# A state space mixer's decay sums: made per group on TensorE, or once with a spread over partitions by DMA

## The chip, the cores and the metric

The kernel runs on one core of a Trainium2 chip. The metric is the device time of one execution in microseconds (us). It works through semaphores that are written by hand: each engine has a program of its own, in order, and waits for counts that the others raise.

## The reference

Two layers over 512 prompt tokens and 8 sample tokens, float32, width 1024. Layer 0 is attention and gated linear attention with an MLP; layer 1 is the state space mixer, which the change touches, with another MLP. The mixer has 32 heads of 64 channels in 8 groups of 4, state 128, chunks of 128 tokens:

```python
cum = jnp.cumsum((dt * a_neg).reshape(bsz, n, q_len, n_g, hpg), axis=2)
seg = jnp.exp(jnp.where(causal, cum_t[..., :, None] - cum_t[..., None, :], -jnp.inf))
cb = jnp.einsum('bntgk,bnsgk->bngts', cm, bm)
y_intra = jnp.einsum('bngts,bngjts,bnsgjp->bntgjp', cb, seg, xdt)
to_end = jnp.exp(cum[:, :, -1:] - cum)
u = jnp.einsum('bnsgk,bnsgj,bnsgjp->nbgjpk', bm, to_end, xdt)
# state: h_t = exp(dt_t A) h_{t-1} + dt_t x_t B_t^T
y_inter = jnp.einsum('bntgk,nbgjpk,bntgj->bntgjp', cm, s_start, jnp.exp(cum))
```

A sample token takes one step of the recurrence: its state (64 x 128 for each head) is scaled by its decay, dt x B^T is added, and the product with C is its output.

## The kernel before

Activations lie with channels on partitions and the 520 tokens along the row. Weights come as units of 8 blocks of 128x128 (512 KB) through a ring of 8 slots, loaded by SyncE. A unit is 16 products (8 blocks by two halves of 260 tokens).

The mixer stage runs over 8 groups, from about 922 to 1441 us of the profile. `mix` (L1953 on VectorE, L1363 on ScalarE), `ssd_mix` (L1047 on TensorE) and `states` (L461 on GpSimd) do group g, and between its steps, to fill the time, TensorE projects the six units of group g+1 (`project(0)` to `project(5)`), while ScalarE and VectorE take them through the causal convolution (`conv_in`, `taps`, `conv_tanh`, `finish`). Groups 1 to 6 are three turns of a hardware loop with two groups each; 0 and 7 stand outside, and group 7 multiplies the first output units instead of a next group's.

The order of TensorE within a group: `ssd_tokens` (L944) turns B and x of the group and three sample vectors to token rows, and sums the decay logs of one group in small products (L951, L952, L953; the x part, L959, needs the banks that the preceding group's norm leaves at `ystd`, L1401 and L1403). Then `project(0)`, half the outer products B x^T of the samples (`sample_outer`, L963, contraction over 8 rows), `ssd_cb` (L975), `project(1)`, the other half, `ssd_spread` (L983) for heads 2 and 3, `project(2)`, heads 0 and 1, `project(3)` with the 16 sample outputs between its products (`sample_y`, L998), `ssd_intra` (L1013), `project(4)`, `ssd_inter`, `project(5)` and `ssd_norm`. `ssd_spread` puts the running sum of a head, over all source partitions alike, into PSUM, by a product of broadcast decay logs with a triangle.

VectorE subtracts from that, for each of the 4 chunks of a head, the source's own sum and takes the minimum with 0 (`differences`, L1980). ScalarE makes from it the decays of the outputs (`efeat`, L1384) and the exponential of `seg` (L1385), VectorE multiplies by `cbm` (L2013). For the samples GpSimd builds `sxdiag` in the space of `seg` (L468) and scales the states `ss0` (L477); VectorE adds the outer products from PSUM (`step_states`, L1972), one half ahead of `taps(nxt, 1 - d, 0)`, one behind `taps(nxt, 1 - d, 1)`. `prepare` (L1879) copies a group's steps and decay logs. The waits on `ssm_stepped` and `seg_ready` in `sample_y` and `ssd_intra` are those by which TensorE depends on all this.

ScalarE's table load stands at L1399 for the root, and at L1371 for the exponentials behind it. GpSimd's queue carries `ssm0` (1 MB a group, first in `states`), the new states (1 MB, L480) and `pssm` (L482).

## Time and profile before

| | |
|---|---|
| median of 3 runs | 1935.43 us (1935.29 to 1935.89) |
| the profiled execution | 1935.07 us, of which the span of the trace is 1933.3 |
| TensorE (PE) busy | 1856.6 us, 96% of the span |
| VectorE (DVE) busy | 1065.1 us, 55% |
| ScalarE (ACT) busy | 354.3 us, 18% |
| GpSimd (POOL) busy | 147.2 us, 8% |
| DMA | 227.43 MB, mean 118 GB/s |
| chain that ended last | PE 87%, DVE 7%, DMA 2%, ACT 2% |

The trace is one execution. PE is TensorE's matmul, DVE VectorE, ACT ScalarE, POOL GpSimd. A float32 product shows as two records (x32 is a unit of 16), and records of neighbours overlap a little, so the time of a block is read from its start to the start of the next. Idle time of an engine matters where the engine at the bound waits for it.

### The profile page before, as it was taken

How to read it: one execution, taken by the hardware profiler on the slowest of the kernel's cores; microseconds unless marked ns; L12 is line 12 of the kernel's file. 1: busy time of each engine (PE TensorE's matmuls, PEld its weight loads, DVE VectorE, ACT ScalarE, POOL GpSimd, SP SyncE). 2: the span in 40 equal slices, each digit the busy share in tenths (PEclk: the TensorE clock that was granted, in tenths of full speed). 3: DMA queues.
4: the chain of work that ended last, by engine and by line, in shares of the span. 5: the costliest groups of instructions: out<-in, count | busy, mean ns of one | idle time of the engine just before them, and what ended most of it. 6: DMA issues, size and time to landing. Idle time of an engine off the chain costs nothing.

```text
span 1933.3 us, 23888 instructions
## 1 busy us (share of the span) xinstructions
PE 1856.6 (96%) x8882; PEld 1562.0 (81%) x8882; DVE 1065.1 (55%) x2013; ACT 354.3 (18%) x856; POOL 147.2 (8%) x188
## 2 busy tenths in 40 slices
PE   7999989998999999989999999999999999999995
PEld 5776688776888888878888878888888888888884
DVE  4443753537544454555687778778643544445454
ACT  2322001111220032011222222322110121012100
POOL 0000220000000000000111011101100000000001
PEclk9999959788999999998999999999999999999997
DMA  7111531004545756541123212221303342343221
GB/s 248 58 55 56 174 120 44 24 17 164 223 176 217 267 192 238 195 154 54 49 97 102 91 44 101 95 82 57 112 34 130 110 153 92 146 169 149 88 87 44
DMA packets 47586, 227.43 MB, mean 118 GB/s; under 512 B 7080, under 2 KB 10168, under 8 KB 44416
## 3 DMA queue, kind: packets, MB, share of 16 engines
q1 hardware_dynamic: 37312, 123.74, 18.8%
q0 software_dynamic: 10032, 102.30, 13.8%
q8 instruction: 61, 1.00, 0.2%
q14 instruction: 37, 0.30, 0.1%
q10 hardware_dynamic: 144, 0.09, 0.0%
HBM read 210.78 MB, written 82.40 MB: 152 GB/s over the span
## 4 chain that ended last, share of the span: by engine, by line
PE 87%; DVE 7%; DMA 2%; ACT 2%; issue 2%; POOL 0%; DVEq 0%; SPq 0%; ACTq 0%
PE bank L904 40%; PE bank L517 30%; PE bank L1095 2%; PE bank L994 2%; PE bank L659 1%; PE bank L972 1%; PE bank L1023 1%; PE bank L619 1%; PE bank L603 1%; PE bank L1007 1%; DVE rstd L1435 1%; PE bank L1028 1%; DMA ring<-units 1%; DMA gath<-cache_v 1%; PE bank L1037 1%
## 5 line engine op out<-in xcount | busy, mean ns | idle before, releaser
L517 PE MATMUL bank<-hn,ring 128*128 128x260 f32 x2304 | 553.6, 393 | 5.5 <-DVE hn L1453 4.5
L517 PEld LDWEIGHTS bank<-hn,ring 128*128 128x128 f32 x2304 | 434.1, 194 | 77.0 <-issue 14.3
L904 PE MATMUL bank<-hid,ring 128*128 128x260 f32 x1024 | 231.0, 382 | 0.0
L904 PEld LDWEIGHTS bank<-hid,ring 128*128 128x128 f32 x1024 | 194.6, 190 | 29.9
L904 PE MATMUL bank<-hid,ssum 128*128 128x260 f32 x768 | 174.2, 382 | 0.0
L904 PEld LDWEIGHTS bank<-hid,ssum 128*128 128x128 f32 x768 | 145.9, 190 | 22.4
L904 PE MATMUL bank<-hn,ring 128*128 128x260 f32 x512 | 124.9, 387 | 2.8 <-DVE hnt L1712 2.8
L904 PE MATMUL bank<-hnt,ring 128*128 128x260 f32 x512 | 123.2, 383 | 0.0
L1732 DVE TENSOR_TENSOR u<-bank,p1c 128x260 f32<-128x260 f32 x48 | 20.6, 429 | 184.7 <-PE bank L904 183.1
L904 PE MATMUL bank<-hnt,ssum 128*128 128x260 f32 x512 | 118.9, 385 | 1.8 <-DVE hid L1741 1.8
L904 PEld LDWEIGHTS bank<-hn,ring 128*128 128x128 f32 x512 | 98.3, 192 | 18.6 <-DVE hnt L1712 3.2
L904 PEld LDWEIGHTS bank<-hnt,ssum 128*128 128x128 f32 x512 | 97.9, 191 | 17.5 <-DVE hid L1741 2.2
L904 PEld LDWEIGHTS bank<-hnt,ring 128*128 128x128 f32 x512 | 97.6, 191 | 15.1
L1737 DVE TENSOR_TENSOR u<-bank,u 128x260 f32<-128x260 f32 x48 | 20.6, 429 | 123.0 <-PE bank L904 122.8
L1296 ACT ACTIVATE hid<-hid 128x260 f32<-128x260 f32 x96 | 40.3, 420 | 258.0 <-DVE hid L1738 178.3
L517 PE MATMUL bank<-mixT,ring 128*128 128x260 f32 x224 | 65.7, 459 | 9.9 <-DVE h L1684 9.9
L1898 DVE SCALAR_TENSOR_TENSOR conv<-xe,pg,conv 128x512 f32<-128x512 f32 x96 | 72.2, 752 | 3.4
L1143 ACT ACTIVATE hn<-h 128x520 f32<-128x520 f32 x40 | 25.0, 635 | 262.9 <-DVE h L1768 153.4
L517 PEld LDWEIGHTS bank<-mixT,ring 128*128 128x128 f32 x224 | 50.8, 231 | 25.6 <-DVE h L1684 12.4
L1308 ACT ACTIVATE p1c<-bank 128x260 f32<-128x260 f32 x48 | 18.6, 387 | 244.9 <-PE bank L904 244.9
L904 PE MATMUL bank<-hn,ssum 128*128 128x260 f32 x256 | 61.3, 382 | 0.0
L517 PE MATMUL bank<-yout,ring 128*128 128x260 f32 x256 | 58.1, 391 | 2.4 <-DVE h L1684 2.4
(338 smaller groups left out, 2340.1 us busy)
## 6 DMA issues: line engine op xcount, KB each, us to landing
ring<-units SPq DMA_DIRECT2D x224, 512.0 KB, 4.1
ss<-ssm POOLq DMA_DIRECT2D x8, 1024.0 KB, 5.8
out_ssm<-ss POOLq DMA_DIRECT2D x8, 1024.0 KB, 5.8
out_win_k<-cache_k POOLq DMA_DIRECT2D x8, 1022.0 KB, 8.8
out_win_v<-cache_v POOLq DMA_DIRECT2D x8, 1022.0 KB, 6.4
gath<-cache_k POOLq DMA_DIRECT2D x24, 256.0 KB, 3.8
gath<-cache_v POOLq DMA_DIRECT2D x24, 256.0 KB, 3.7
h<-xT SPq DMA_DIRECT2D x4, 520.0 KB, 5.3
```

The source lines that it names most:

```text
L517: x = mm(half(n), ring[:, s, k], src[:, first + k, cols], start=start and k == blocks[0], stop=last and k == blocks[-1])
L603: mm(B[4 + j][:, 0:(j + 1) * P], qr[rows, j * P:(j + 1) * P], kr[rows, 0:(j + 1) * P], start=True, stop=True).then_inc(sem("scored"), 1)
L619: mm(B[7][AD * e:AD * e + AD, kt * P:TP], vtok[:, kt, AD * e:AD * e + AD], pt[:, PT_AT[kt]:PT_AT[kt] + TP - kt * P], start=kt == 0, stop=k ...
L659: x = mm(out[:, hp, b, :], gath[:, n % SLOTS, i, hp * P:(hp + 1) * P], spt[:, i, b * AH + 2 * hp:b * AH + 2 * hp + 2], start=b == 0 and hp ...
L904: x = mm(bank[:, 0:LO], weight(m, w, q % (DC // 2)), operand(m, q), start=q == 0 and m not in (2, 3), stop=q == every - 1, skip_group_chec ...
L994: x = mm(B[4 + j][:, t * P:(t + 1) * P], dag[:, d, t, j:j + 1].to_broadcast((P, P)), tri[:], start=True, stop=True)
L1095: x = mm(bank(n), ring[:, w, k], yout[:, part * DC + k, cols], start=part == 0 and k == 0, stop=part == 1 and k == DC - 3, skip_group_chec ...
L1143: run(hn[:, k], h[:, k], ACT.Square).then_inc(squares, 1)
L1296: ins = run(out, src, ACT.Relu)
L1732: do(V.tensor_tensor(u2[:], B[5][:, 0:LO], p1c[:], ALU.add), "banks_read")
L1737: do(V.tensor_tensor(u3[:], B[7][:, 0:LO], u2[:], ALU.add), "banks_read")
L1898: cdo(V.scalar_tensor_tensor(out, xe[:, j, tap:tap + TP], pg[:, d, 4 * j + tap:4 * j + tap + 1], out, ALU.mult, ALU.add), "taps_done" if t ...
```

## The change

- Decay sums are made once, ahead of group 0. TensorE makes, for all 32 heads, running sums with heads on partitions (`cums_summed`, 4 products into B[4]) and, into B[6], running sums with tokens on partitions, chunk sums and the samples' decay logs (3 products). ScalarE and VectorE put them into a table `tab` (steps, sums, exponentials of chunk sums, of what is left to the chunk's end, of the samples). TensorE waits for `tab_ready` before group 0. A group copies its part to `tabg`; the copies in `prepare`, the small products and three small exponentials go.
- The sums with heads on partitions are written to a DRAM scratch `cums`; per group GpSimd's queue loads four rows of it, spread over all 128 partitions, into `seg` (1 MB). `ssd_spread` and `differences` go.
- ScalarE computes from it the `efeat` exponentials, then, by Relu with scale -1 and the own sum as bias, the bounded difference, 4 per head, and the exponential with scale -1.
- The samples' `sxdt` (8 x 256) is written to a DRAM scratch `sxs` and loaded again, spread over 128 partitions, as `xb` (1 MB). VectorE's `step_states` multiplies it by the column of B of each sample and adds: 8 scalar_tensor_tensor of 128x256 instead of 4 additions of 128x512 from PSUM. Both halves now stand behind `taps(nxt, 1 - d, 1)`. `sample_outer`, `sxdiag` and one of the three sample transpositions go.
- `ssm0` is loaded behind `cums`, and the wait for `ssm_out` moves from the end of `states` to just before that load.
- The scratch tiles of the step sizes (`dtmp`) are laid over the later part of `yout`.

The diff, cut: removed lines stand in the functions above, and are shown here only where the order is what matters.

```diff
+F_DT, F_CUM, F_DEC, F_END, F_SAMPLE = (CJ * i for i in (0, NT + 1, 2 * NT + 1, 3 * NT + 1, 4 * NT + 1))
+TAB = F_SAMPLE + CJ * NB
...
+        late_yout = flat(yout[:])[:, 2 * T:]
+        many = (NT + 1) * CH_ALL
+        dtmp = late_yout[:, 0:9 * many].rearrange("p (i t k) -> p i t k", i=9, t=NT + 1)
+        dts = dtmp[:, 7:9]
+        sad = late_yout[0:NB, 9 * many:9 * many + NB * CH_ALL].rearrange("k (b h) -> k b h", b=NB)
+        cumrows = late_yout[0:CH_ALL, 9 * many + NB * CH_ALL:9 * many + NB * CH_ALL + TP]
+        xb = sb("xb", [P, NB, CJ * CHD], stack=c)
         c.close()
+        cums = nc.dram_tensor("cums", (CH_ALL, TP), F32, kind="Internal").ap()
+        sxs = nc.dram_tensor("sxs", (CG, NB * GW), F32, kind="Internal").ap()
...
                 if g:
                     pool.wait_ge(sem("y_intra"), g)
+                else:
+                    pool.wait_ge(sem("tab_begun"), 1)
+                    pool.dma_start(cums, cumrows).then_inc(sem("rows_out"), 16)
+                    pool.wait_ge(sem("rows_out"), 16)
+                pool.dma_start(flat(seg[:]), cums[CJ * g:CJ * g + CJ].rearrange("j t -> (j t)").unsqueeze(0)
+                               .to_broadcast((P, CJ * TP))).then_inc(sem("cums_in"), 16)
+                if g:
+                    pool.wait_ge(sem("ssm_out"), g * 16)
+                pool.dma_start(flat(ss0[:]), A["ssm0"][g]).then_inc(sem("ssm_in"), 16)
                 pool.wait_ge(sem("sxdt_ready"), g + 1)
+                pool.dma_start(sxs[g].rearrange("(b c) -> b c", b=NB), flat(sxdt[:])).then_inc(sem("rows_out"), 16)
+                pool.wait_ge(sem("rows_out"), g * 16 + 32)
+                if g:
+                    pool.wait_ge(sem("ssm_stepped"), g * 2)
+                pool.dma_start(flat(xb[:]), sxs[g].unsqueeze(0).to_broadcast((P, NB * GW))).then_inc(
+                    sem("sx_in"), 16)
                 pool.wait_ge(sem("ssm_in"), g * 16 + 16)
                 for half in (slice(0, NB // 2), slice(NB // 2, NB)):
                     s = ss0[:, half].rearrange("p b j q -> p (b j) q")
+                    sample = F_SAMPLE + CJ * half.start
+                    decays = tab[:, g, sample:sample + CJ * NB // 2].unsqueeze(2)
                     nc.gpsimd.tensor_tensor(s, s, decays.to_broadcast((P, NB // 2 * CJ, CHD)), ALU.mult).then_inc(
                         sem("ssm_decayed"), 1)
                 pool.wait_ge(sem("ssm_read"), g + 1)
                 pool.dma_start(A["ssm1"][g], flat(ss0[:])).then_inc(sem("ssm_out"), 16)
                 pool.wait_ge(sem("states_kept"), g + 1)
                 pool.dma_start(A["pssm"][g], flat(pssm[:])).then_inc(sem("pssm_out"), 16)
...
+                for i in range(2):
+                    x = pe.transpose(B[7][0:NB, i * P:(i + 1) * P], conv[:, d, i, TP:T], ident[:])
...
                     pe.wait_ge(sem("y_read"), g)
                 ssd_tokens(g, d)
                 project(0)
-                sample_outer(g, 0)
                 ssd_cb(g, d)
                 project(1)
-                sample_outer(g, 1)
-                ssd_spread(g, d, (2, 3))
                 project(2)
-                ssd_spread(g, d, (0, 1))
                 project(3, sample_y(g, d, products))
...
+            pe.wait_ge(sem("dt_folded"), 2)
+            for t in range(NT):
+                x = mm(B[4][0:CH_ALL, t * P:(t + 1) * P], dts[:, 1, t], tri[:], start=True, stop=True)
+            x.then_inc(sem("cums_summed"), 1)
+            mm(B[6][:, 0:NT * CH_ALL], tri[:], flat(dts[:, 1, 0:NT]), start=True, stop=True)
+            mm(B[6][:, NT * CH_ALL:2 * NT * CH_ALL], ones, flat(dts[:, 1, 0:NT]), start=True, stop=True)
+            mm(B[6][:, 2 * NT * CH_ALL:512], ones[0:NB], flat(sad), start=True, stop=True).then_inc(
+                sem("cums_summed"), 1)
+            pe.wait_ge(sem("tab_ready"), 1)
             ssd_mix(0, 0, lambda j, between=None: ssd_project(1, j, between))
...
                 if nxt is not None:
                     conv_in(nxt, 0)
                     conv_tanh(nxt, 1 - d, 0)
                     conv_in(nxt, 1)
                     conv_tanh(nxt, 1 - d, 1)
+                act.wait_ge(sem("ssamp_read"), g + 1)
+                act.wait_ge(sem("cums_in"), g * 16 + 16)
+                for j in range(CJ):
                     rows = slice(CHD * (j % 2), CHD * (j % 2) + CHD)
+                    run(efeat[rows, j // 2, :], flat(seg[:, j])[rows, P:TP], ACT.Exp).then_inc(
+                        sem("decays_featured"), 1)
+                act.wait_ge(sem("decays_featured"), g * 4 + 4)
+                def bounded(j):
+                    for t in range(NT):
+                        own = F_CUM + CJ * t + j
+                        ins = run(seg[:, j, t], seg[:, j, t], ACT.Relu, scale=-1.0, bias=tabg[:, own:own + 1])
+                    ins.then_inc(sem("seg_bounded"), 1)
+                heads = (2, 3, 0, 1)
+                bounded(heads[0])
+                for i, j in enumerate(heads):
+                    if i + 1 < CJ:
+                        bounded(heads[i + 1])
+                    act.wait_ge(sem("seg_bounded"), g * 4 + (i + 1))
+                    run(flat(seg[:, j]), flat(seg[:, j]), ACT.Exp, scale=-1.0).then_inc(sem("seg_expd"), 1)
                     if i == 1 and nxt is not None:
...
+            act.wait_ge(sem("cums_summed"), 1)
+            run(cumrows, B[4][0:CH_ALL, :], ACT.Copy).then_inc(sem("tab_begun"), 1)
+            act.wait_ge(sem("cums_summed"), 2)
+            by_chunk = lambda first, count: B[6][:, first:first + count * CH_ALL].rearrange(
+                "p (t g j) -> p g t j", t=count, g=CG)
+            by_group = lambda first, count: tab[:, :, first:first + count * CJ].rearrange(
+                "p g (t j) -> p g t j", j=CJ)
+            run(by_group(F_DEC, NT), by_chunk(NT * CH_ALL, NT), ACT.Exp).then_inc(sem("tab_begun"), 1)
+            run(by_group(F_SAMPLE, NB), by_chunk(2 * NT * CH_ALL, NB), ACT.Exp).then_inc(sem("tab_begun"), 1)
+            act.wait_ge(sem("dt_folded"), 3)
+            run(by_group(F_END, NT), by_group(F_END, NT), ACT.Exp).then_inc(sem("tab_ready"), 1)
...
+            do(V.tensor_tensor(sad, dts[0:NB, 1, NT].unsqueeze(1).to_broadcast((NB, NB, CH_ALL)),
+                               deltac[:].unsqueeze(2).to_broadcast((NB, NB, CH_ALL)), ALU.mult), "dt_folded")
...
+                    dve.wait_ge(sem("rows_out"), g * 16 + 16)
+                mdo(V.tensor_copy(tabg[:], tab[:, g]))
+                steps = tabg[:, F_DT:F_CUM].rearrange("p (t j) -> p t j", j=CJ)
+                decays = tabg[:, F_DEC:F_END].rearrange("p (t j) -> p t j", j=CJ)
+                toend = tabg[:, F_END:F_SAMPLE].rearrange("p (t j) -> p t j", j=CJ)
+                mdo(V.tensor_copy(flat(ssamp[:]), B[7][0:NB, 0:2 * P]), "ssamp_read")
+                mdo(V.tensor_tensor(sxdt[:], ssamp[:].rearrange("b i (j q) -> b (i j) q", j=2),
+                                    steps[0:NB, NT].unsqueeze(2).to_broadcast((NB, CJ, CHD)), ALU.mult),
                     "sxdt_ready")
                 dve.wait_ge(sem("x_turned"), g + 1)
...
                 def step_states(half):
+                    if half == 0:
+                        dve.wait_ge(sem("sx_in"), g * 16 + 16)
...
+                    for b in range(4 * half, 4 * half + 4):
+                        s = flat(ss0[:, b])
+                        mdo(V.scalar_tensor_tensor(s, xb[:, b], conv[:, d, 2, TP + b:TP + b + 1], s, ALU.mult,
+                                                   ALU.add), "ssm_stepped" if b % 4 == 3 else None)
                 for i in range(2):
                     mdo(V.tensor_scalar(yT[:, i], conv[:, d, i], pg[:, d, 20 + i:21 + i], None, ALU.mult))
                 if nxt is not None:
                     prepare(nxt, 1 - d)
                     taps(nxt, 1 - d, 0)
...
                     finish(nxt, 1 - d, 0)
                     taps(nxt, 1 - d, 1)
+                step_states(0)
                 step_states(1)
-                for i, j in enumerate((2, 3)):
-                    dve.wait_ge(sem("decays_spread"), g * 4 + (i + 1))
-                    differences(j)
                 if nxt is not None:
                     finish(nxt, 1 - d, 1)
                     taps(nxt, 1 - d, 2)
...
             gate(0, 0, 1)
+            by_group = lambda first, count: tab[:, :, first:first + count * CJ].rearrange(
+                "p g (t j) -> p g t j", j=CJ)
+            do(V.tensor_copy(by_group(F_DT, NT + 1), dts[:, 0].rearrange("p t (g j) -> p g t j", g=CG)))
+            dve.wait_ge(sem("tab_begun"), 3)
+            sums = lambda i: B[6][:, i * NT * CH_ALL:(i + 1) * NT * CH_ALL].rearrange(
+                "p (t g j) -> p g t j", t=NT, g=CG)
+            do(V.tensor_copy(by_group(F_CUM, NT), sums(0)))
+            do(V.tensor_tensor(by_group(F_END, NT), sums(1), by_group(F_CUM, NT), ALU.subtract), "dt_folded")
+            dve.wait_ge(sem("tab_ready"), 1)
```

## Rows read from the trace of the kernel before

**Rows 1.** Stretches, group 1: length, busy us of PE, PEld, DVE, ACT, POOL; clock, DMA.

```profile
985.90:1049.80 63.90, 63.59 (x352) 53.92 (x351) 50.32 (x91) 16.75 (x41) 9.43 (x6) 1.00 0.25 85
```

**Rows 2.** The timeline of PE in group 1: start us, us, line, operation, idle before.

```profile
987.75 1.09 PE L959 MATMUL bank<-ident,conv 128*128 128x128 f32 x8 [0.31 <-ACT ystd L1401]
988.68 7.18 PE L517 MATMUL bank<-hn,ring 128*128 128x260 f32 x32
995.79 1.98 PE L972 MATMUL bank<-seg,ssamp 8*128 8x512 f32 x4
997.70 1.16 PE L979 MATMUL bank<-conv 128*128 128x128 f32 x8
...
1007.71 2.05 PE L994 MATMUL bank<-tri,dag 128*128 128x128 f32 x16
1009.60 7.18 PE L517 MATMUL bank<-hn,ring 128*128 128x260 f32 x32
1016.61 1.95 PE L994 MATMUL bank<-tri,dag 128*128 128x128 f32 x16
...
1029.08 2.57 PE L1023 MATMUL bank<-seg,xdt 128*64 128x128 f32 x32
```

**Rows 3.** The timeline of PE at the head of group 0.

```profile
923.14 0.29 PE L951 MATMUL bank<-dag,tri 128*128 128x16 f32 x2
...
923.92 1.09 PE L959 MATMUL bank<-ident,conv 128*128 128x128 f32 x8
```

**Rows 4.** The timeline of PE in group 3 and, last row, group 5.

```profile
1137.16 2.74 PE L994 MATMUL bank<-tri,dag 128*128 128x128 f32 x16 [1.73 <-DVE cbm L1996]
1139.70 8.20 PE L517 MATMUL bank<-hn,ring 128*128 128x260 f32 x32
...
1268.38 3.51 PE L994 MATMUL bank<-tri,dag 128*128 128x128 f32 x16 [1.82 <-DVE cbm L1996]
```

**Rows 5.** Stretches with the granted clock, and PE's timeline ahead of the second.

```profile
1139.00:1140.00 1.00, 1.00 (x6) 1.00 (x5) 0.96 (x2) 0.00 (x0) 0.00 (x0) 0.50 0.00 0
1450.00:1452.00 2.00, 2.00 (x11) 1.74 (x10) 0.91 (x3) 0.64 (x1) 0.00 (x0) 1.00 0.33 45
...
1448.26 7.56 PE L1118 MATMUL bank<-yout,ring 128*128 128x260 f32 x32 [1.66 <-DVE h L1684]
```

**Rows 6.** Groups of DVE instructions, 980 to 1400 us: xcount, busy us, mean ns, idle before.

```profile
L1898 DVE SCALAR_TENSOR_TENSOR conv<-xe,pg,conv 128x512 f32<-128x512 f32 x72 | 54.1, 752 | 2.5
...
L1895 DVE TENSOR_SCALAR conv<-xe,pg 128x512 f32<-128x512 f32 x24 | 13.1, 546 | 14.0 <-ACT xs L1345 12.5 <-DVE sadg L1887 0.9
...
L2031 DVE TENSOR_TENSOR std<-st,dec 128x256 f32<-128x256 f32 x18 | 7.6, 425 | 0.6
```

**Rows 7.** DVE's timeline, first in group 1, then at the head of group 3.

```profile
995.45 2.16 DVE L1938 SCALAR_TENSOR_TENSOR yout<-yT,pg,yrstd 128x520 f32 x1 [0.16 <-DVE yout L1938]
...
1117.51 0.19 DVE L1959 COPY cum<-bank 128x32 f32<-128x32 f32 x1 [3.18 <-issue]
```

**Rows 8.** Groups of ACT instructions, 870 to 1460 us.

```profile
L1385 ACT ACTIVATE seg<-seg 128x512 f32<-128x512 f32 x32 | 19.9, 623 | 0.4
...
L1343 ACT ACTIVATE xe<-bank 128x260 f32<-128x260 f32 x32 | 12.3, 384 | 70.5 <-PE bank L517 70.5
...
L1371 ACT ACT_TABLE_LOAD x7 | 9.0, 1283 | 7.0 <-DVE ssamp L1960 7.0
...
L1345 ACT ACTIVATE xs<-bank 128x8 f32<-128x8 f32 x32 | 5.9, 184 | 0.0
...
L1401 ACT ACTIVATE ystd<-bank,normc 128x260 f32<-128x260 f32 x8 | 3.7, 461 | 6.6 <-PE bank L1044 6.6
```

**Rows 9.** Groups of POOL instructions, the same stretch.

```profile
L477 POOL TENSOR_TENSOR ss<-ss,sadec 128x1024 f32<-128x1024 f32 x16 | 33.2, 2091 | 0.0
```

**Rows 10.** DMA issues of the stage: KB each, median us to landing.

```profile
ss<-ssm POOLq DMA_DIRECT2D x7, 1024.0 KB, 5.3
...
out_pssm<-pssm POOLq DMA_DIRECT2D x8, 128.0 KB, 1.9
```

107 lines of the change are left out of this document (15 added, 92 removed).

## The prediction, made before the changed kernel was run

> **What bounds the kernel now.** I read three views: the busy time by stretch, the order of the work on TensorE (PE) in one group of the state space stage, and the same for the groups that differ. A group, the piece between two runs of `ssd_tokens`, lasts 63.9 us, and PE is busy for 63.59 of them at the full granted clock, 2.4 GHz, while VectorE (DVE) is busy for 50.3 [rows 1]. So what PE does in the stage is paid one to one, and another engine counts only where PE comes to wait for it. The small products that the change takes out lie between the weight units in plain sight: two blocks of `sample_outer` (L972) of 1.91 us from start to next start, and two of `ssd_spread` (L994) of 1.89 and about 1.85 us [rows 2]. Two of eight groups (3 and 5, each the first of a turn of the loop) are longer: PE waits 1.73 and 1.82 us for `cbm`, and then runs slower: 2.74 and 3.51 us for a block that takes 2.05 elsewhere, 8.20 for a unit of 7.18 [rows 2, 4]. The granted clock there is 0.50, 1.2 GHz [rows 5].
>
> **Removed on PE.** Outer 2 x 1.91 plus spread 1.89 + 1.85 (rather less than its 1.95, since blocks overlap) is 7.6 us a group, 61 us in eight [rows 2]. Groups 3 and 5 also lose their stall with its clock: 1.73 + 0.69 + 1.02 = 3.4, and 1.82 + 1.46 = 3.3 us, together 6.7 [rows 4]. They are given another stall below.
>
> **Small matmuls in `ssd_tokens`.** One transposition and L951 to L953 go: from 923.14 to 923.92 is 0.78, with a transposition 0.9 us [rows 3]. That is a gain in group 0 only. In the seven others L959 waits for ScalarE's (ACT) `ystd` anyway, now 0.31 us [rows 2]. Taking 0.9 us of work from ahead of it makes the wait about 1.2 us, with the same start of L959. Gain zero; a new hole seven times. Does the clock fall in it? A hole of 1.66 us between dense products left it at 1.00, the one of 1.73 behind an 8-row product did not [rows 4, 5]. Since this hole is shorter than both I take it as harmless. If it is not, it costs what group 5 showed, about 1.5 us a time.
>
> **Moved on DVE, and a new wait.** DVE loses 16 `differences` and four additions, and gets eight scalar_tensor_tensor of 128x256 in `step_states`. That form isn't in the trace. Ends: 0.425 us for a two-operand one of this size, and 0.752 for twice the size with scalar operands [rows 6]; I take 0.45 plus 0.03 between, so 3.85 us in all (3.6 to 4.6). DVE is not the bound as a sum. The place matters: both halves of `step_states` now stand behind `taps(nxt, 1)`, and PE wants `ssm_stepped` before `project(3)`. From the end of `project(1)`: copying its banks into `xe` and `xs` takes ACT about 0.85 (0.38 twice and 0.18, overlapping, plus the start) [rows 8], four taps 0.55 + 3 x 0.75 + gaps = 2.9 [rows 6], `step_states` 3.85, signals 0.1: 7.7 us. PE has only `project(2)`, 7.1 [rows 2], between. So it waits 0.6 to 0.75 us in groups 0, 1, 2, 4 and 6: 3.5 us. Group 7 has no taps and no wait.
>
> In groups 3 and 5 DVE starts late: it stands still for 3.18 us, in which nothing that it waits for comes ("issue"), until 1117.5, when L959 has long started [rows 7]; the others start some 2.3 us earlier in the group. Behind it stand the token products, the reciprocal and the two `yout` operations, stretched while GpSimd (POOL) decays the states (2.16 us for the second, POOL 2 x 2.09) [rows 7, 9]. POOL's decays now start after a small write and an issue instead of after 3.6 us of `sxdiag`, about the same time. This leaves DVE some 2.6 us late at `taps(nxt, 1)` where 0.3 was slack: a stall of 3.3 us, twice. It is longer than those which lowered the clock [rows 4], so 1.7 us more each. Cost 10 us, of which 6.6 is wait.
>
> **Moved on ACT.** The table load (1.28 us, L1371) moves to the first tanh [rows 8]; there it delays `conv_in(nxt, 1)` to the moment when `project(1)` ends anyway, so nothing. The bounds are 16 Relu of 128x128 with a pointer as bias. Between 128x8 at 0.184 and 128x260 at 0.384 a plain one would be 0.28; the one with a pointer shows 0.461 for 260, so 0.08 more: 0.36, of which 0.1 overlaps with the next, 4 us a group [rows 8]. Work that is hidden if the last `seg` is ready before `ssd_intra` comes to heads 0 and 1. From the end T of `taps(nxt, 1)`: tanh 0.7, four `efeat` 1.6, eight bounds 2.3, two exponentials and four bounds 2.4 make T+7; `conv_in(2)` T+7.9, taps T+10.8, tanh, four bounds and two exponentials T+14, the last product T+14.8. PE is at heads 0 and 1 at T+3.9 (`step_states`) + 10.6 (`project(3)` with its 16 columns) + 1.25 = T+15.8 [rows 2]. Slack 1 us, cost nothing; it is the tightest cover of the change.
>
> The Trainium skill (ScalarE: Activation LUTs, What ACT_TABLE_LOAD costs) gives 280 ns + 0.833 ns an element for an ACTIVATE with a pointer bias, 93 of them overlapped. That would be 387 ns each, by my estimate 0.1 us more on each four; the slack would hold, and the sum stays the same.
>
> **Added DMAs, all on POOL's queue.** Per group 1 MB of `cums` spread into `seg`, a small write of `sxdt` and 1 MB of `sxs` spread into `xb`. A transfer of 1 MB lands in 5.3 us, a small write in 1.9 [rows 10]. `cums` is issued behind the `pssm` write and ahead of `ssm0`: it is wanted about 34 us later. `ssm0` is put behind it, some 5 us later than now, and still lands before `sxdt` is ready 13 us on. `xb` is issued some 3.3 us after `sxdt_ready` and wanted 16 us later. In group 0 all of this starts only behind the scratch write, with 2 MB queued ahead of the `sxdt` write: about 17 us of about 21. Both hidden. Whether a row that is read for 128 partitions lands as a plain 1 MB does is not in the trace: lower end 5.3 us, upper end open, and the rival below.
>
> **Added once ahead of group 0.** PE: four sums with 32 columns of weights at 0.27 and three products, 2.1 us. Then it waits for `tab_ready`: two exponentials (0.7), DVE's copy and subtraction (0.6), an exponential (0.3) and signals (0.2): 1.8 us. So 3.9 us, all exposed. Light work and a hole of this length behind it resembles the case where the clock fell [rows 4], 1.7 more: 5.6 us (3.5 to 7).
>
> **Sum.** 61 + 0.9 + 6.7 - 3.5 - 10 - 5.6 = 49.5 us off the profiled execution of 1935.07 us, 0.36 under the median of the runs shown, 1935.43. Forecast 1886 us. With every new hole at its low end and no fall of the clock it is 1935 - 61 - 0.9 - 6.7 + 2 + 6 + 3.5 = 1878.
>
> **Rivals.**
> (a) The hole ahead of L959 lowers the clock in each of seven groups: 7 x 1.5 = 11, 1897 us. For it: 1.73 us did [rows 4]. Against: 1.66 didn't [rows 5].
> (b) The `seg` chain is the one that ends last, because Relus don't overlap (12 x 0.1 us before `conv_in(2)`, and efeats and exponentials wait for one another too): 3 us later against 1 us of slack, 2 us in seven groups and some clock, 1902 us.
> (c) Slower: Relu and Exp do not stand in one table. Then each turn between them is a load of 1.28 us, six in a group: four before `conv_in(2)`, two behind it, 7.7 us against 1 us of slack, so 6.7 us in seven groups, 47 us, with a clock fall of 1.7 each time, 12 more: 1945 us. It decides at about 7 us of added ACT chain a group. In the profile Copy, Square, Tanh and Exp follow each other without a load, seven loads for 32 exponentials of `seg` alone [rows 8]; Relu behind Exp isn't seen. 5%.
> The Trainium skill (ScalarE: Activation LUTs, Table sets: the hidden batching unit) says that relu is filler in every set and names it in exp's. By that rule (c) does not happen.
> (d) The spread transfers are slow. Nothing shows up to 16 us of landing, then each microsecond costs eight; slower than now from about 22 us, four times the plain transfer. At 18 us: 1902 us. 6%, of which 2% slower.
>
> **How the numbers follow.** Forecast, 1878 to 1892: 54%. (a) 14%, (b) 14%, (c) 5%, (d) 6%, and 7% that less is lost than I see (the late start in groups 3 and 5 not repeated, 1872 to 1878). The range takes in the forecast with (a) and (b): 1876 to 1904. A measurement tells 0.2%, 4 us, from no change. Faster by more 0.92, within 0.01, slower 0.07.
>
> **What would show it.** Right: no PE line for outer or spread; groups of about 56.8 us where they had 63.9; PE waiting for the states ahead of `project(3)`, under 1 us in five groups and over 3 in groups 3 and 5 with a clock of 0.50 behind it; L959's successor waiting 1.2 us for `ystd`; 4 us between the last unit and group 0. Wrong: PE waiting for `seg` (b, and table loads between Relu and Exp for c), for `xb` (d), or 0.50 of clock behind each `ssd_tokens` (a).

## The result, and the profile of the changed kernel

| | before | changed |
|---|---|---|
| median, on the same chip | 1935.66 us (1935.29 to 1942.07) | 1881.30 us (1877.73 to 1884.54) |
| ratio, 95% interval | | 0.9715 (0.9697 to 0.9732) |
| the profiled execution | 1935.07 us, span 1933.3 | 1877.73 us, span 1875.9 |
| the mixer stage of that execution | 922.38 to 1441.18, 518.8 us | 919.60 to 1383.48, 463.9 us |
| a group, regular / 3 / 5 | 63.8 / 67.3 / 67.2 us | 57.3 to 57.5 us, all of them |

The stage is taken from the first product behind group 0's projection (L948 before, the sums at L1066 now) to the end of group 7's norm products. The change is 54 us faster. All of it is in the mixer stage: 54.9 us there. In the rest of this pair of executions the changed kernel comes to the stage 2.8 us earlier (919.60 for 922.38), where most of what lies ahead is layer 0, which the change doesn't touch, and is 0.3 us slower behind it; the same kernel executed again began its stage 6 us later, with a mean clock of 0.77 in the stretch from 200 to 350 us where this one had 0.80. Differences of a few microseconds are therefore read from the stage, group by group, and not from the total.

The page of the changed kernel, busy time of each engine:

```profile
PE 1783.4 (95%) x8520; PEld 1512.1 (81%) x8520; DVE 1018.9 (54%) x1889; ACT 389.1 (21%) x964; POOL 128.9 (7%) x205
```

PE has 73 us less work, of which 55 reach the time. The timeline of PE in the stage: the lead-in, then the places of group 1 where something is left out or waited for (start us, us, line, operation, idle before):

```profile
919.60 1.06 PE L1066 MATMUL bank<-tri,yout 128*32 128x128 f32 x8
...
923.63 0.66 PE L966 MATMUL bank<-ident,conv 128*128 128x128 f32 x4 [1.70 <-ACT tab L1428]
924.12 0.38 PE L968 MATMUL bank<-ident,conv 128*8 128x128 f32 x2
924.34 1.66 PE L974 MATMUL bank<-ident,conv 128*128 128x128 f32 x8
925.79 8.28 PE L535 MATMUL bank<-hn,ring 128*128 128x260 f32 x32
...
983.28 1.09 PE L974 MATMUL bank<-ident,conv 128*128 128x128 f32 x8 [1.10 <-ACT ystd L1405]
...
1007.48 0.70 PE L535 MATMUL bank<-hn,ring 128*128 128x260 f32 x2 [1.17 <-DVE ss L1992]
...
1018.26 2.57 PE L1011 MATMUL bank<-seg,xdt 128*64 128x128 f32 x32
```

The transposes L974 answer to L959 in [rows 2] and [rows 3]; no row is left of L972 and L994. What PE waits for in the stage, in total, times, and the longest:

```profile
PE bank L974 <- ACT ystd L1405: 7.7, 7, 1.1
PE bank L535 <- DVE ss L1992: 6.5, 6, 1.2
PE bank L966 <- ACT tab L1428: 1.7, 1, 1.7
PE bank L535 <- issue: 1.0, 1, 1.0
```

The second row is the new wait for the stepped states ahead of `project(3)`, 0.99 to 1.17 us in each of groups 1 to 6; the last is the same wait in group 0. The clock stays at 1.00 behind both kinds of hole in the groups. The lead-in is 4.03 us from L1066 to L966, and behind it the clock was 0.78 from 923.7 to 925.3 and 0.75 from 926 to 930: L974 takes 1.66 us for 1.09, the unit 8.28 for 7.18.

VectorE at the head of group 3, where before it stood still for 3.18 us at 1117.51 [rows 7]:

```profile
1096.22 0.42 DVE L1939 SCALAR_TENSOR_TENSOR gz<-gz,bank 128x260 f32<-128x260 f32 x1 [1.91 <-ACT gz L1355]
1096.56 0.42 DVE L1941 SCALAR_TENSOR_TENSOR gz<-gz,bank 128x260 f32<-128x260 f32 x1
1097.28 0.21 DVE L1971 COPY tabg<-tab 128x100 f32 x1 [0.30 <-PE bank L968]
```

It goes on with the next group after 0.30 us, on PE's signal. This is where the forecast went astray, and the first experiments are about it. The state steps, 980 to 1400 us (xcount, busy us, mean ns, idle before), and the DMA issues of the stage (KB each, median us to landing):

```profile
L1992 DVE SCALAR_TENSOR_TENSOR ss<-xb,conv,ss 128x256 f32<-128x256 f32 x56 | 27.2, 485 | 2.6
```

```profile
seg<-cums POOLq DMA_DIRECT2D x8, 1024.0 KB, 4.8
ss<-ssm POOLq DMA_DIRECT2D x8, 1024.0 KB, 7.5
xb<-sxs POOLq DMA_DIRECT2D x8, 1024.0 KB, 5.0
```

A row spread over 128 partitions lands as fast as a plain 1 MB [rows 10].

### The profile page after: what moved, and what is told of

It is laid out like the page before. It is cut to its first block, busy times and chain, and to the rows that moved or that the text cites. A ratio compares the mean times of both kernels' runs of the same rounds, so it can differ in the third digit from the quotient of the medians.

```text
span 1875.9 us, 23013 instructions
## 1 busy us (share of the span) xinstructions
PE 1783.4 (95%) x8520; PEld 1512.1 (81%) x8520; DVE 1018.9 (54%) x1889; ACT 389.1 (21%) x964; POOL 128.9 (7%) x205
## 4 chain that ended last, share of the span: by engine, by line
PE 84%; DVE 9%; DMA 2%; issue 2%; ACT 2%; POOL 0%; DVEq 0%; ACTq 0%; SPq 0%
PE bank L922 41%; PE bank L535 28%; PE bank L1089 2%; PE bank L677 1%; DVE ss L1992 1%; DVE conv L1910 1%; PE bank L1011 1%; PE bank L637 1%; PE bank L621 1%; PE bank L995 1%; DVE rstd L1450 1%; PE bank L1016 1%; DMA ring<-units 1%; DVE yrstd L1948 1%; DMA gath<-cache_v 1%
## 5 line engine op out<-in xcount | busy, mean ns | idle before, releaser
L535 PE MATMUL bank<-mixT,ring 128*128 128x260 f32 x224 | 60.7, 433 | 9.4 <-DVE h L1699 9.3
```

Of the source, the lines that this page charges most:

```text
L535: x = mm(half(n), ring[:, s, k], src[:, first + k, cols], start=start and k == blocks[0], stop=last and k == blocks[-1])
```

## The experiments

Each kernel was compared with the kernel before on its chip. The table gives medians; the changed kernel was executed once more beside the last of them, and its ratio there, 0.9713, is the one that ratios are held against. A group's length is read from one `ssd_tokens` to the next.

| kernel | median us | ratio to before, 95% interval | groups in its profile, us |
|---|---|---|---|
| before, VectorE's loop written out | 1928.34 | 0.9958 (0.9943 to 0.9974) | 63.8, all |
| changed, 50 satisfied waits a group | 1902.66 | 0.9810 (0.9787 to 0.9832) | 57.3 to 57.5; 3 and 5: 71.7 |
| changed, 16 satisfied waits a group | 1908.84 | 0.9848 (0.9826 to 0.9870) | 57.3 to 57.5; 3: 70.1, 5: 71.7 |
| changed, steps early | 1872.68 | 0.9670 (0.9649 to 0.9690) | 56.0 |
| changed, sums early | 1879.94 | 0.9713 (0.9694 to 0.9732) | 57.3 to 57.5 |
| changed, outer products back on PE | 1906.09 | 0.9837 (0.9815 to 0.9860) | 60.25 |
| changed, `efeat` made twice | 1889.83 | 0.9772 (0.9747 to 0.9797) | 58.6 |
| changed, `xb` three transfers later | 2018.00 | 1.0433 (1.0397 to 1.0468) | 68.3 to 82.6 |
| changed, `xb` one transfer later | 1971.34 | 1.0186 (1.0146 to 1.0227) | 64.8 to 72.8; 0: 57.6 |
| steps and sums early | 1870.51 | 0.9664 (0.9641 to 0.9686) | 56.0 |
| and a unit over the norm | 1858.44 | 0.9596 (0.9583 to 0.9608) | 54.7, one 55.3 |
| changed, once more | 1881.92 | 0.9713 (0.9696 to 0.9731) | 57.3 to 57.5 |

### Where does VectorE's late start come from?

Before, it stood still for 3.18 and 3.27 us at the start of groups 3 and 5, the first groups of loop turns 2 and 3. First the loop is taken away in the kernel before:

```diff
-            with dve.Fori(0, (CG - 2) // 2) as i:
+            for i in range((CG - 2) // 2):
                 mix(i * 2 + 1, 1, i * 2 + 2, i * 2)
                 mix(i * 2 + 2, 0, i * 2 + 3, i * 2 + 1)
```

> The kernel before with one edit: VectorE's loop over the six middle channel groups is written out (no loop on VectorE; its instructions and their order stay the same, and the other engines keep their loops). It computes the same. Before, VectorE started 3.18 us and 3.27 us late at 1117.51 and 1248.72 us, at the first instruction of loop turns 2 and 3, with nothing to wait for, and groups 3 and 5 lasted 67.3 us where the regular ones lasted 63.8. Theory A (the turn of VectorE's loop: its body of 624 instructions is fetched anew when it jumps back): without the jump the late starts go, groups 3 and 5 last about 63.8 us, and the kernel is about 6.7 us faster than before (about 1929). Theory B (the late start belongs to what the groups do, or to the other engines' jumps, or to work waiting on another engine that the records don't show): groups 3 and 5 stay at 67.3 us, no change.

Measured: 8.1 us faster by the ratio (5 to 11), and 63.82 to 63.83 us for each of the groups 1 to 7, 3 and 5 included: 3.46 and 3.35 us off those two, 6.8 together. PE has no wait for `cbm` any more. Theory A holds as to the place: the late start belongs to the jump back of VectorE's loop. Then the opposite, length put into the body of the changed kernel's loop where VectorE idles:

```diff
+                for _ in range(25):
+                    dve.wait_ge(late_consts_in, 16)
                 dve.wait_ge(sem("y_inter"), g + 1)
...
                 mdo(V.tensor_tensor(ysq[:, 0], ysq[:, 0], ysq[:, 1], ALU.add), "ysq_ready")
+                for _ in range(25):
+                    dve.wait_ge(late_consts_in, 16)
```

> The changed kernel, with 50 waits for a semaphore that has long had its value added to VectorE's program for each group, 25 in each of two places where it idles for other engines anyway. Its loop body grows from 526 to 626 instructions, near the 624 of the kernel before. It computes the same. Theory A (late start at the jump back of a loop body too long to be held): VectorE starts groups 3 and 5 about 3.2 us late again, PE stalls there ahead of project(3) some 3 us more and these two groups last 60 to 62 us where the others last 57.4: 4 to 8 us slower than the changed kernel, none of it in groups 1, 2, 4, 6. Theory B (the late start is gone for another reason, such as the missing spread products or the missing writes of the diagonals): groups 3 and 5 last 57.4 us as before the padding; if the waits aren't quite covered, every group grows alike by under 1 us.

The timeline of VectorE at the head of group 3 and of PE ahead of its `project(3)`, then stretches of that group (length, busy us of PE, PEld, DVE, ACT, POOL; clock, DMA):

```profile
1096.79 0.42 DVE L1941 SCALAR_TENSOR_TENSOR gz<-gz,bank 128x260 f32<-128x260 f32 x1
1100.73 0.21 DVE L1971 COPY tabg<-tab 128x100 f32 x1 [3.52 <-issue]
...
1125.11 1.24 PE L535 MATMUL bank<-hn,ring 128*128 128x260 f32 x2 [3.83 <-DVE ss L1992]
```

```profile
1110.00:1119.00 9.00, 9.00 (x43) 7.80 (x42) 8.01 (x14) 2.53 (x5) 0.00 (x0) 1.00 0.19 60
...
1125.00:1131.00 6.00, 5.89 (x18) 5.02 (x19) 2.91 (x6) 3.70 (x13) 0.00 (x0) 0.51 0.00 0
...
1143.00:1149.00 6.00, 6.00 (x33) 5.14 (x33) 2.75 (x5) 0.73 (x3) 0.60 (x1) 0.50 0.45 153
1149.00:1155.00 6.00, 6.00 (x36) 5.21 (x35) 4.96 (x14) 0.86 (x2) 0.00 (x0) 1.00 0.32 109
```

The mechanism that the prediction had for these two groups came back with 100 waits more in the body: a late start of 3.52 us, a stall of 3.83 and 3.80 us (forecast 3.3), nothing in the even groups. Its price was under-estimated all the same: behind the stall the granted clock is 0.50, 1.2 GHz, from 1125 to about 1149 us, and the group is 14.2 us longer, 2.7 of it wait and 11.5 clock. The total is 21 us slower than the changed kernel by the medians and 19 by the ratios, where 4 to 8 were expected; the trace, with 28 us in the two groups, is of the slowest of five executions (1895.61 to 1907.92 us). How long a body may be is asked by a third kernel, the same with 8 waits in each place:

> The changed kernel with 16 waits for a semaphore that has long had its value added to VectorE's program for each group, 8 in each of the two places, in place of 50: its loop body grows from 526 to 558 instructions, where 626 brought the late start of 3.52 us back at the start of turns 2 and 3. It computes the same. Theory A (the late start has a sharp limit of body length, and 558 is on the side of 526 or of 626): either no change, groups of 57.4 us, or the whole of it, groups 3 and 5 of 71.7 us and about 25 us slower. Theory B (the late start grows with the body's length or with the number of waits, in proportion): about a third of it, 1 us late, of which PE feels 0.3 to 1 us in groups 3 and 5, 1 to 2 us slower in all.

VectorE starts 3.57 us late, and again there are 70.1 and 71.7 us in groups 3 and 5, stalls of 3.86 us, 27 us slower than the changed kernel beside it. So it is not in proportion.

The body lengths in these expectations (526, 558, 624, 626) are not what VectorE executes. Counted in the records of the traces, from one jump back to the next, a turn of its loop has 378 instructions in the kernel before, 312 in the changed one, 362 and 328 with 50 and 16 waits a group (each two of the added waits make one instruction), and 281 with the outer products back. Turns of 328, 362 and 378 start late at the jump back, those of 281 and 312 don't. Where between 312 and 328 it changes wasn't tried. The added waits stand in group 0 as well, ahead of the loop, and so move the place where its body begins; that the length alone decides is not shown. A long turn by itself isn't enough on every engine: TensorE's has 739 records before and 635 in the changed kernel, and it goes on within 0.3 us of its jump.

The queue that carries instructions points to what VectorE waits for, the instructions at the head of the loop: packets, MB and share of 16 engines from 920 to 1440 us, first in the changed kernel, then in the one with 50 waits more (the kernel before has 17 packets there, 9 with the loop written out, and the kernel with 16 waits more 17):

```profile
q14 instruction: 7, 0.06, 0.0%
```

```profile
q14 instruction: 18, 0.15, 0.1%
```

The packets lie where the late starts are. In the changed kernel there is none from 1060 to 1330 us, which takes in the jumps back ahead of groups 3 and 5. In the kernel before one falls into the first late start, from 1114.5 to 1117.5 us:

```profile
q14 instruction: 1, 0.01, 0.6%
```

There is one in each of the other late starts too: in the second of this kernel and in both of each padded kernel.

The Trainium skill (Runtime: NRT & Kernel Launch, Instruction fetch mechanics) says that most engines hold 512 instructions in blocks of 256, that refilling them is mostly hidden where the program runs straight on, and that a taken branch to a place that isn't held forces a fetch before execution goes on. The traces agree with the forced fetch, 3.2 to 3.6 us each time. They don't show the 512: a turn of 328 is late already, and where in a block a body begins is not in them.

### What the two parts are worth

The sample outer products go back to PE in the changed kernel, the sums stay (diff cut):

```diff
-                    for b in range(4 * half, 4 * half + 4):
-                        s = flat(ss0[:, b])
-                        mdo(V.scalar_tensor_tensor(s, xb[:, b], conv[:, d, 2, TP + b:TP + b + 1], s, ALU.mult,
+                    for j in range(2):
+                        b = 4 * half + 2 * j
+                        s = ss0[:, b:b + 2].rearrange("p b j q -> p (b j q)")
+                        mdo(V.tensor_tensor(s, s, B[4 + j][:], ALU.add), "ssm_stepped" if j else None)
...
                 project(0)
+                sample_outer(g, 0)
                 ssd_cb(g, d)
                 project(1)
+                sample_outer(g, 1)
```

> The changed kernel with one of its two parts undone: the sample outer products are made on PE again, from the diagonals that POOL writes (8 matmuls with three transposes of 8 tokens rather than two, in each group), and VectorE adds them from the banks in four instructions instead of eight fused ones; the sums of decay logs stay as changed. It computes the same. Theory A (the PE time that the outer products took is what this part saves, and the waits behind it are small): in the kernel before, the four matmuls of 128 by 512 took about 3.5 us a group; against that the stall of 1.0 to 1.17 us ahead of project(3) goes, since the steps then stand where they stood: 2.5 to 3 us a group and some 3.5 in the last, about 22 us slower than the changed kernel, near 1903. Of the gain of the whole change some 22 us are then this part's and 25 and more the other's. Theory B (the cumulative sums carried nearly all of it, and the outer products were paid back by the stalls of the new place): within 6 us of the changed kernel.

Measured: groups of 60.25 us for 57.39 in the mean, 2.86 each, and 24 us more than the changed kernel by the two ratios to before (0.9837 less 0.9713, of 1937). Theory A, a little over its number. Of the 6.4 us by which a regular group got shorter, 3.6 are the sums' and 2.9 the outer products': those freed 3.8 us of PE [rows 2] and paid 1.1 back as the wait for the steps.

### The wait for the steps, the lead-in

`step_states(0)` and `(1)` go ahead of `finish(nxt, 1 - d, 0)` and `taps(nxt, 1 - d, 1)`. In the same edit, and not in the lines below, ScalarE's bounds and exponentials go ahead of the next group's tanh, and VectorE's products by `cbm` for heads 2 and 3 ahead of `finish(nxt, 1 - d, 1)`:

```diff
+                step_states(0)
+                step_states(1)
                 if nxt is not None:
                     finish(nxt, 1 - d, 0)
                     taps(nxt, 1 - d, 1)
-                step_states(0)
-                step_states(1)
```

> The changed kernel, with VectorE's eight state steps put ahead of finish 0 and taps 1 of the next group (they stood behind), and ScalarE's bounds and exponentials of the log sums ahead of the next group's copies and tanh, so that the intra-chunk products are made in that order too. It computes the same. Theory A (the 1.0 to 1.17 us that PE waits for the stepped states ahead of project(3) in each of groups 0 to 6 is the place of the steps in VectorE's queue, and nothing is close behind it): these stalls go, seven times about 1.05 us: 6.5 to 7.5 us faster than the changed kernel, groups of 56.3 us. Theory B (another chain, the convolution's taps or the log sums, stands within a microsecond behind): PE stalls later in the group instead, ahead of the next group's transposes or of the intra-chunk products, and 0 to 3 us are left; slower if the taps come too late.

Measured: groups of 56.04 us, 1.35 less each, and no stall ahead of `project(3)`; 8.3 us faster than the changed kernel by the two ratios. Theory A, somewhat more than the waits themselves (1.08 in the mean): nothing stands close behind, with the log sums moved as well; the steps alone weren't moved. The other edit moves one unit over the lead-in (and, not in the lines below, the second gate of group 0 behind the table):

```diff
-            for j in range(1, SSD_UNITS):
+            for j in range(1, SSD_UNITS - 1):
                 ssd_project(0, j)
...
                 sem("cums_summed"), 1)
+            ssd_project(0, SSD_UNITS - 1)
             pe.wait_ge(sem("tab_ready"), 1)
```

> The changed kernel, with the sums of the decay logs taken ahead of the last unit of group 0's projection rather than behind it, and the second gate of group 0 behind the table on ScalarE and VectorE. It computes the same. Theory A (the lead-in is worth what the trace of the changed kernel shows: a hole of 1.70 us in PE while the table is made, and a clock fallen to a half behind it that costs about 1.6 us more over the x transposes and the first unit): with 7.2 us of projection over the hole both go: about 3.3 us faster than the changed kernel. Theory B (the clock falls there whatever the hole, or the table is late for another reason): at most 1.7 us, or nothing.

The timeline of PE there:

```profile
917.42 1.06 PE L1066 MATMUL bank<-tri,yout 128*32 128x128 f32 x8
...
919.68 7.28 PE L535 MATMUL bank<-hn,ring 128*128 128x260 f32 x32
926.80 0.60 PE L966 MATMUL bank<-ident,conv 128*128 128x128 f32 x4
...
928.32 7.18 PE L535 MATMUL bank<-hn,ring 128*128 128x260 f32 x32
```

No hole, and the clock is 1.00 from 917 to 936. From the sums to group 1 there are 65.36 us with the moved unit (7.12) in them, so 58.24 for 61.75: 3.5 us, as expected (3.3). The total doesn't show it apart (0.9713, the changed kernel's ratio), since that interval is 0.2% to either side. With both edits:

> The changed kernel with the state steps early and the log sums ahead of the next group's tanh on ScalarE, and with the sums of decay logs ahead of the last unit of group 0's projection, both edits of the two runs before together. It computes the same. Theory A (the two are independent: stalls ahead of project(3) in the groups, hole and clock of the lead-in): about 9 us from the first and 3.5 from the second, 12 to 13 us faster than the changed kernel, about 1869. Theory B (they meet in group 0, where the second gate now stands in the way of the first): the first edit's gain alone, about 1872.

1870.51 us, groups of 56.04 and the short lead-in both: the two don't meet. That is 9.5 us faster than the changed kernel by the ratios, where 12 to 13 were expected; in the traces the gain of the stage is whole: from group 0 to group 7 it is 390.96 us for 402.05, 11.1 less, 3.0 of them in group 0, and the lead-in without the moved unit is 1.8 us shorter.

### How much room have the log sums and the spread inputs?

ScalarE's four `efeat` exponentials are made twice:

```diff
+                for j in range(CJ):
+                    rows = slice(CHD * (j % 2), CHD * (j % 2) + CHD)
+                    run(efeat[rows, j // 2, :], flat(seg[:, j])[rows, P:TP], ACT.Exp).then_inc(
+                        sem("featured_again"), 1)
+                act.wait_ge(sem("featured_again"), g * 4 + 4)
```

> The changed kernel with ScalarE's four exponentials of the decays over the samples made twice in each group: 2.15 us more on ScalarE ahead of the bounds of the log sums, with one more wait between. It computes the same. Theory A (the chain of log sums over ScalarE has little room: in group 1 the last exponential ended at 1016.88 and PE took up the intra-chunk products at 1018.26, so that about 1.2 us of delay are free): 2.3 us of delay give 0.7 to 1.1 us a group, 5 to 8 us slower than the changed kernel; more if the clock falls behind it. Theory B (the chain has several microseconds of room): no change.

The timeline in group 1, ScalarE's second round and PE at the intra-chunk products:

```profile
1010.06 2.16 ACT L1378 ACTIVATE efeat<-seg 64x384 f32<-64x384 f32 x4
...
1022.18 1.13 ACT L1394 ACTIVATE seg<-seg 128x512 f32<-128x512 f32 x2
...
1024.68 1.55 PE L1011 MATMUL bank<-seg,xdt 128*64 128x128 f32 x16 [0.60 <-DVE yT L2022]
```

2.2 us more on ScalarE make each group 1.25 us longer, 8.8 us in seven; by the ratios it is 11 (0.9772 less 0.9713). So the chain has about 1 us of room, the figure of the prediction (T+14.8 against T+15.8). The clock didn't fall behind it.

The load of `xb` is put back by transfers of the same 1 MB to another DRAM array, each waited for; three of them, then one:

```diff
+                for r in range(3):
+                    pool.dma_start(junk[r], sxs[g].unsqueeze(0).to_broadcast((P, NB * GW))).then_inc(
+                        sem("junk_out"), 16)
+                    pool.wait_ge(sem("junk_out"), 16 * (3 * g + r + 1))
                 pool.dma_start(flat(xb[:]), sxs[g].unsqueeze(0).to_broadcast((P, NB * GW))).then_inc(
```

> The changed kernel with the load of the spread sample inputs put back: ahead of it in each group the same 1 MB is spread from the scratch into another DRAM array three times, each waited for. It computes the same. Theory A (the load has some 12 us of room: 5.0 us from issue to landing at 985.83, needed at 1003.2 in group 1): three transfers of 5 to 6 us each are 15 to 18 us of delay, of which 3 to 6 reach PE as a longer stall ahead of project(3) in each group; with the clock fallen behind some of them 25 to 80 us slower than the changed kernel. Theory B (the room is larger than the trace shows, or the extra transfers run faster): no change.

> The changed kernel with the load of the spread sample inputs put back by one transfer of 1 MB a group, spread from the scratch into another DRAM array and waited for. It computes the same. Three such transfers put it back by 16.2 us in group 1 and 3.8 us of that reached PE, so its room there is about 12.4 us. Theory A (room of about 12 us, so one transfer of 5 to 6 us is hidden whole): groups stay at 57.3 to 57.5 us, no change in the stage. Theory B (the transfers also slow the ring's weights or the log sums, which share the DMA engines, and that was part of the cost of three): a stall ahead of a unit or ahead of the log sums, 3 us or more in all.

Three cost 137 us by the medians, beyond what either theory had, and one cost 89 us, where 12 us of room should have hidden it. With three, VectorE waited for `xb` itself in seven of the eight groups. Who waited for that load, us and times:

```profile
DVE ss L1997: 51.3, 7
```

So theory A's mechanism held there, beyond its size: PE's stalls ahead of `project(3)` are 5.0 to 13.7 us in groups 0 to 6. With one transfer the load was indeed hidden in groups 0 to 6 (in group 7 VectorE waited 5.96 us), and the time is lost elsewhere. The timeline of group 1 of the kernel with one transfer:

```profile
994.74 0.54 POOL L493 DMA_DIRECT2D xb<-sxs  x1 [4.74 <-DMA junk<-sxs]
994.83 5.05 DVE L2001 TENSOR_SCALAR yT<-conv,pg 128x520 f32<-128x520 f32 x2
995.29 3.77 POOL L501 TENSOR_TENSOR ss<-ss,tab 128x1024 f32<-128x1024 f32 x2
...
1009.81 4.22 DVE L1997 SCALAR_TENSOR_TENSOR ss<-xb,conv,ss 128x256 f32<-128x256 f32 x8
...
1014.08 1.23 PE L540 MATMUL bank<-hn,ring 128*128 128x260 f32 x2 [4.15 <-DVE ss L1997]
```

`xb` was issued at 994.74 and landed in 5.5 us, over nine before the steps began at 1009.81. But the decays of the states stand behind that issue in GpSimd's queue and came 5.3 us later. They now run beside `yT<-conv,pg`, two operations that take 1.02 us together in the changed kernel: 5.05 here, 4.0 more, for 3.77 us of GpSimd. Of that 3.0 us are left at the steps, as the first `yout` is shorter (0.76 for 1.24) and a wait ahead of the taps goes. PE's stall is 4.15 us instead of 1.17, and behind it the clock is 0.50 until about 1040 us: 72.8 us for a group of 57.5. In the changed kernel the decays fall beside the reciprocal, which takes its 3.40 us with and without them (it is 3.40 in the kernel with one transfer, too, where nothing runs beside it); only their last 0.7 us reach the first `yout`:

```profile
985.93 3.40 DVE L1948 RECIPROCAL yrstd<-ystd 128x520 f32<-128x520 f32 x1
...
986.40 3.77 POOL L496 TENSOR_TENSOR ss<-ss,tab 128x1024 f32<-128x1024 f32 x2
```

In the kernel with three transfers they fell, in group 1, on the taps of the convolution: 6.16 us for three operations of 2.33 together. So for one transfer both theories fell, and a third stands in their place: what had no room in GpSimd's queue was the compute behind the DMA, before the DMA itself. It is read from the rows; a kernel that puts the transfer back but leaves the decays in place wasn't run, so the room of `xb` itself is known only as more than these 5.3 us and less than the 16.2 us by which three transfers delay it in group 1, where it lands as the steps begin, 3.8 us late.

The Trainium skill (SBUF — State Buffer, Who interferes with whom) says that VectorE and GpSimd share one pair of ports, held by one operation whole while the other waits, and that this concerns operations with two inputs in SBUF, and tensor_scalar where it runs in a mode that takes both ports. The rows of these two kernels agree in the lengths: VectorE was longer by 4.0 and 3.8 us for 3.77 of GpSimd. That this tensor_scalar ran in such a mode is not in the trace. The kernel before agrees as well (last section).

### A version that beats both

The largest hole left was the one of 1.10 us ahead of the transposes of x, seven times. On top of both edits PE takes `project(0)` ahead of them, and VectorE the norm ahead of `xdt`:

```diff
-                ssd_tokens(g, d)
+                ssd_turn_bc(g, d)
+                if isinstance(g, int) and g == 0:
+                    ssd_turn_x(g, d)
                 project(0)
+                if not (isinstance(g, int) and g == 0):
+                    ssd_turn_x(g, d)
                 ssd_cb(g, d)
...
+                if prev is not None:
+                    normed(prev, 1 - d)
                 dve.wait_ge(sem("x_turned"), g + 1)
...
-                if prev is not None:
-                    normed(prev, 1 - d)
```

> The version with early state steps and early sums, and one edit more: in every group but the first PE takes project(0) ahead of the eight transposes of x instead of behind them, so that 7.2 us of products lie over the time in which ScalarE makes ystd; VectorE makes the norm of the group before ahead of the products of x with the step sizes. It computes the same. Theory A (the hole of 1.10 us ahead of the x transposes, seven times, is only ystd's latency, and VectorE has the room to take the norm first): seven holes go, 7 to 8.5 us faster than the version without this edit, groups of about 54.9 us, near 1863. Theory B (the token products of VectorE come later, and with them the steps or the taps: the stall returns ahead of project(3)): no change or up to 5 us slower.

1858.44 us, 0.9596 (0.9583 to 0.9608), against 0.9713 of the changed kernel on the same chip: 23 us faster than that. Groups of 54.72 us, 1.32 less than without this edit, 8.7 us from group 0 to the first output unit. The median fell by more than that, 12 us, and by the ratios 13; in the two traces 1.1 us lie ahead of group 0 and 1.7 behind the stage, and no edit accounts for them. One group, 2, is 55.31: there the small write of `sxdt` took 3.35 us to be seen instead of 1.39, the decays fell beside a `yout` (4.39 us for 0.76), and PE waited 0.33 us for the steps. The changed kernel beside it:

> The changed kernel once more, unedited, beside the others on the same chip: a base for their differences. About 1881 us, groups 1 to 6 of 57.3 to 57.5 us; what differs between its trace and the first one of the changed kernel lies outside the stage.

## Why the prediction was right, and where it was wrong

Forecast 1886 us, measured 1881.3: 4.7 us off, within the range, and in part by luck, as the end of this section says. By its steps:

- **Removed on PE, 61 us and 6.7 us.** Right. A regular group fell from 63.83 to 57.39 us in the mean, 6.44; with the wait of 1.08 given back the removed work is 7.5 of the 7.6 worked out from [rows 2]. The stalls of groups 3 and 5 with their clock went.
- **The hole ahead of the x transposes.** Right: 1.2 us forecast, 1.10 measured, seven times, and no fall of the clock behind it. Rival (a) fell with that. It is no loss against before, but it was 8.7 us that the last version could fetch.
- **The new wait for the steps, 3.5 us.** Mechanism right, size off. It is 1.0 to 1.17 us in every group from 0 to 6, 7.5 us. The term that was mis-sized is the eight operations of the form that [rows 6] did not have: 485 ns each and 4.22 us in all for the 3.85 taken, at about the middle of the bounds of 3.6 to 4.6. Groups 3 and 5 belong in this term, too.
- **Groups 3 and 5, 10 us.** This is the step that failed. The late start of 3.18 us in [rows 7] was carried over as if it belonged to these two groups of the work. It belonged to the jump back of VectorE's loop, and the change shortens a turn of it from 378 instructions to 312, which start without it. What the row said was "issue": the engine waited for nothing that another engine does, and both cases lay at the first instruction of a loop turn. That was to be followed up: what is different about those two groups in the program, and does the change touch it. The prediction had 7% on the case that the late start doesn't come back, and gave no reason for it.
- **The price of such a stall, 1.7 us of clock.** Wrong where it could not be seen in the total: where the late start was brought back, the clock cost 11.5 us in one group. In the kernel before PE waited 1.7 to 1.8 us, ahead of the small products L994, and the clock was back after 3.4 us; the stalls of 3.8 us ahead of `project(3)` left it at 0.50 for 20 to 24 us. Whether the length or the place makes the difference no run separates. Had the body stayed long, the changed kernel would have come out near 1903 to 1909 us, as the two padded kernels did.
- **Lead-in, 5.6 us.** Right: 4.03 us from L1066 to L966 (3.9 forecast), then 0.57 in L974 and 1.10 in the unit (1.7 forecast), 5.7.
- **Log sums on ScalarE (rival b).** Right in the result: PE took up heads 2 and 3 at 1018.26, without a wait, and the experiment gives about 1 us of room, as worked out. The size of the Relus was off: 0.387 us each (L1380, mean of 112) and 5.0 us a group, for 0.36 and 4; 0.387 is the prediction's other estimate, which it left out of the sum.
- **Table loads (rival c).** No load between Relu and Exp.
- **Spread transfers (rival d).** They land in 4.8 and 5.0 us, so it did not come about. Its condition, "nothing up to 16 us of landing, slower from about 22", is about a load that lands late, and no run has that alone: `xb` issued 5.3 us later was hidden itself, yet the kernel was slower than before already (1971 us), through the decays behind it in GpSimd's queue. The prediction followed what stands behind the new load in GpSimd's queue only as to when the states are ready, and not as to what VectorE does meanwhile.

The sum as it should have been: 61 + 0.9 + 6.7 - 7.5 - 5.7 = 55.4 us, where the stage shows 54.9. The forecast came out close because the 10 us too many of groups 3 and 5 stand against the 4 us too few of the waits, 6 net. That is luck: the late start was carried over wrongly, and its price was under-estimated, and the first error kept the second from showing.

## What to carry to other kernels

When a profile shows an engine idle by "issue" in some groups and not in others, ask which instruction of the program stands there before its time is carried into the forecast: here it was the turn of a long loop, and it went and came with the size of its body. A stall ahead of dense products on PE costs more than its own length once the clock falls behind it (2.7 us of wait, 14 in all), so that here a wait of one microsecond was harmless and one of four was not. And where a DMA is put into a queue that also computes, count where that compute comes to lie on the engine beside it.

## What the runs showed of the hardware

- The jump back of VectorE's loop cost 3.2 to 3.6 us with turns of 328, 362 and 378 executed instructions and nothing that could be seen with 281 and 312. Each of these late starts has a packet of the instruction queue in it; the changed kernel has none at either of its jumps.
- Waits whose semaphore has long had its value cost next to nothing where VectorE idles (the even groups kept 57.3 us), but 16 instructions of them more in a turn brought the late start back.
- GpSimd's two products of 128x1024 (3.77 us) stopped VectorE's tensor_scalar and scalar_tensor_tensor for 3.6 to 4.0 us, and its reciprocal not at all. In the kernel before they take turns with the two `yout`, one operation at a time: the second product takes 2.35 us for the 1.89 of the first, as it waits for the first `yout`, and the two `yout` take 1.11 and 2.16 us [rows 7] for 0.76 each; GpSimd's part is 4.2 us for 3.77 [rows 9].
- Behind waits of 3.8 to 4.2 us ahead of `project(3)` the granted clock was 0.50 for 10 to 27 us, from late in the wait or just behind it, and not in the order of their length: in the kernel with one transfer more, 27 us behind 4.15 us and 10 behind 4.16. Behind waits of 1.0 to 1.2 us in the same place it stayed at 1.00.
